# The last layer's input projection and gates, with each operand split in two halves for fp32r

**Profiler page.** How to read it: one execution, slowest core, us unless ns; L and a number is a source line. 1 busy time by engine, 2 the same in 40 slices (tenths; PEclk the granted TensorE clock), 3 DMA queues, 4 the chain that set the end, 5 groups by cost and what they waited for, 6 DMA issues and landing times. The chain is left out here.

```text
span 3620.4 us, 32539 instructions
## 1 busy us (share of the span) xinstructions
PE 2908.5 (80%) x10351; PEld 1705.4 (47%) x10351; DVE 1985.8 (55%) x4972; ACT 823.6 (23%) x1889; POOL 1731.2 (48%) x1580
## 2 busy tenths in 40 slices
PE   5987897969977899667897787788889768877776
PEld 3655676635535566334453232266667633322222
DVE  1213343697686577766556766512435465666663
ACT  1023312124321221212122222111332112222221
POOL 0110000555466566877677777700000177777775
PEclk8988899989888999889999999999999889999999
DMA  7764224987689999999999999943221499999998
GB/s 271 247 222 157 64 79 138 340 279 259 214 291 336 338 391 385 363 350 373 350 375 376 378 352 389 386 135 106 82 64 52 145 363 390 392 379 387 383 398 298
DMA packets 417153, 1020.57 MB, mean 282 GB/s; under 512 B 30674, under 2 KB 199898, under 8 KB 416346
## 3 DMA queue, kind: packets, MB, share of 16 engines
q0 software_dynamic: 232064, 847.35, 62.3%
q1 hardware_dynamic: 184874, 171.15, 14.9%
q10 hardware_dynamic: 48, 0.01, 0.0%
HBM read 1015.25 MB, written 3.15 MB: 281 GB/s over the span
## 5 line engine op out<-in xcount | busy, mean ns | idle before, releaser
L1744 PE MATMUL ps<-v_rows,diag 128*128 128x512 f32 x2672 | 1350.7, 634 | 399.6 <-DMA v_rows<-in_peer_v,chosen 390.7
L1676 POOL DMA_INDIRECT u_rows<-in_peer_u,chosen x768 | 841.2, 1095 | 1275.2 <-DVE chosen L1954 818.9
L1847 DVE CUSTOM_DVE_ANT_0 u_rows<-u_rows,h_rows 128x1024 f32<-128x1024 f32 x768 | 933.9, 1220 | 484.3 <-DMA u_rows<-in_peer_u,chosen 439.9
L1683 POOL DMA_INDIRECT v_rows<-in_peer_v,chosen x768 | 861.0, 1121 | 322.6 <-issue 172.8
L1744 PEld LDWEIGHTS ps<-v_rows,diag 128*128 128x128 f32 x2672 | 486.3, 197 | 1116.4 <-DMA v_rows<-in_peer_v,chosen 725.1
L1447 PE MATMUL ps<-arena 128*128 128x256 f32 x1536 | 370.9, 397 | 30.7 <-DMA arena<-in_w_in 30.6
L1807 ACT ACTIVATE diag<-squares,coef 128x128 f32<-128x128 f32 x668 | 246.5, 397 | 598.3 <-PE ps L1744 421.2
L1447 PEld LDWEIGHTS ps<-arena 128*128 128x128 f32 x1536 | 303.7, 201 | 98.7 <-issue 46.6
L563 PE MATMUL ps<-arena 128*128 128x256 f32 (+1 forms) x896 | 212.4, 395 | 38.3 <-DMA arena<-in_w_in 21.1
L1714 PE MATMUL ps<-h,wq 128*128 128x256 f32 x768 | 191.1, 398 | 23.9 <-ACT h L433 13.4
L563 PEld LDWEIGHTS ps<-arena 128*128 128x128 f32 (+1 forms) x896 | 170.4, 193 | 82.2 <-issue 31.0
(11 more groups left out here) (290 smaller groups left out, 2807.9 us busy)
## 6 DMA issues: line engine op xcount, KB each, us to landing
arena<-in_w_in SPq DMA_DIRECT2D x78, 1024.0 KB, 6.1
arena<-in_ada_w POOLq DMA_DIRECT2D x40, 1024.0 KB, 6.0
wq<-in_peer_wq SPq DMA_DIRECT2D x48, 512.0 KB, 9.9
arena<-in_w_branch SPq DMA_DIRECT2D x24, 512.0 KB, 3.8
arena<-in_w_out SPq DMA_DIRECT2D x12, 1024.0 KB, 7.6
u_rows<-in_peer_u,chosen POOLq DMA_INDIRECT x768, 6.6
v_rows<-in_peer_v,chosen POOLq DMA_INDIRECT x768, 6.6
ada_w<-in_ada_w SPq DMA_DIRECT2D x4, 2048.0 KB, 14.1
```

Source lines behind the costliest of these rows:

```text
L1676: nc.gpsimd.indirect_dma_start(x.us[:, n % self.RU, :], None, self.u_rows, bass.IndirectOffsetOnAxis(x.chosen[:, w, q:q + 1], 0)).then_inc ...
L1683: nc.gpsimd.indirect_dma_start(x.vs[:, v % self.RV, :], None, self.v_rows, bass.IndirectOffsetOnAxis(x.chosen[:, w, q:q + 1], 0)).then_inc ...
L1744: ins = nc.tensor.matmul(m.ps[:, half, :], x.dg[:, (self.nth[v] - 1) % self.DIAG, :], x.vs[:, v % self.RV, half * BANK:(half + 1) * BANK], ...
L1847: nc.vector.tensor_tensor_reduce(u, u, x.ht, 1.0, 0.0, ALU.mult, ALU.add, x.dots[:, at:at + 1]).then_inc(self.u_dotted, 1)
```

**Timings so far.**

- time, median of 3 runs: 3637.22 us (3627.18 to 3646.88)
- the profiled execution: time, span: 3622.2 us, 3620.4 us
- mean granted TensorE clock: 0.931
- TensorE matmul busy: 2908.5 us (80%)
- VectorE busy: 1985.8 us (55%)
- GpSimd busy: 1731.2 us (48%)
- ScalarE busy: 823.6 us (23%)

**Reference program.**

```python
pl = modulate(xl, norm1, sh1_l, sc1_l) @ w_in                      # (256, 1024) @ (1024, D_IN)
a_l, b_l, m_l, h_l, gate_l = jnp.split(pl, IN_OFFSETS, axis=-1)    # MLA, GQA, mLSTM, Hyena inputs; gate logits
...                                                                # the four mixers: ya_l, yb_l, yc_l, yd_l
xl = xl + g1_l * merge_branches([ya_l, yb_l, yc_l, yd_l], gate_l, w_branch, w_out)
xl = xl + g2_l * peer(modulate(xl, norm2, sh2_l, sc2_l), peer_wq, peer_subkeys, peer_u, peer_v)

def merge_branches(ys, gate_logits, w_branch, w_out):
    gl = gate_logits.reshape(B, L, N_BRANCH, -1)
    acc = jax.nn.sigmoid(gl[:, :, 0]) * (ys[0] @ w_branch[0])
    for i in range(1, N_BRANCH):
        acc = acc + jax.nn.sigmoid(gl[:, :, i]) * (ys[i] @ w_branch[i])
    return acc @ w_out
```

**Patch.** The last layer gets a stage of its own (alone_last in the place of alone). The weights of the projection and of the gates land in a raw ring of two buffers; ScalarE copies a chunk to float32r (the first half), and GpSimd subtracts that from the raw chunk (the second half, also float32r). The normed latents are split likewise once, by ScalarE and VectorE. Each fp32 product becomes three fp32r products, first by first, first by second, and second by first. The raw buffer is free once GpSimd has made the second half, the halves' buffer once the chunk is multiplied. To make room, the gates' memory goes from 32 to 20 slots, two buffers of Hyena move, and the gates are strewn 12, 8 and 14 ticks to the three stretches, before 14, 8 and 12.

```diff
+class Halves:
+    N = 2
+    def __init__(self, nc, sems, w_in, raw, split):
+        self.nc, self.w, self.raw, self.split = nc, w_in.rearrange("(k p) n -> p k n", p=P), raw, split
+        self.rounded, self.rested, *self.ins = sems("w_rounded", "w_rested", "w_in0", "w_in1")
+    def load(self, sp, c, c0, n):
+        if c >= self.N:
+            sp.wait_ge(self.rested, c - self.N + 1)
+        sp.dma_start(self.raw[:, c % self.N, :, 0:n], self.w[:, :, c0:c0 + n]).then_inc(self.ins[c % self.N], 16)
+    def round(self, act, c, n):
+        act.wait_ge(self.ins[c % self.N], 16 * (c // self.N + 1))
+        self.nc.scalar.copy(self.split[:, c % self.N, 0, :, 0:n], self.raw[:, c % self.N, :, 0:n]
+                            ).then_inc(self.rounded, 1)
+    def rest(self, pool, c, n):
+        b = c % self.N
+        pool.wait_ge(self.rounded, c + 1)
+        self.nc.gpsimd.tensor_tensor(self.split[:, b, 1, :, 0:n], self.raw[:, b, :, 0:n],
+                                     self.split[:, b, 0, :, 0:n].bitcast(F32), ALU.subtract).then_inc(self.rested, 1)
+    def halves(self, c, k, at, n):
+        return [self.split[:, c % self.N, half, k, at:at + n] for half in range(2)]
+class HalvedInput(Part):
+    ticks = 2
+    def __init__(self, nc, sems, h, split, normed):
+        self.nc, self.h, self.split, self.normed = nc, h, split, normed
+        self.rounded, self.rested = sems("h_rounded", "h_rested")
+        self.done = [(self.rested, KD)]
+    def scalar(self, act, i):
+        if i == 0:
+            for k in range(KD):
+                act.wait_ge(self.normed, k + 1)
+                self.nc.scalar.copy(self.split[:, 0, k, :], self.h[:, k, :]).then_inc(self.rounded, 1)
+    def vector(self, dve, i):
+        if i == 1:
+            for k in range(KD):
+                dve.wait_ge(self.rounded, k + 1)
+                self.nc.vector.tensor_tensor(self.split[:, 1, k, :], self.h[:, k, :],
+                                             self.split[:, 0, k, :].bitcast(F32), ALU.subtract).then_inc(self.rested, 1)
+    def halves(self, k, x):
+        return [self.split[:, half, k, x] for half in range(2)]
+def by_halves(nc, out, left, right, first, last):
+    nc.tensor.matmul(out, left[0], right[0], start=first, stop=False)
+    nc.tensor.matmul(out, left[0], right[1], start=False, stop=False)
+    return nc.tensor.matmul(out, left[1], right[0], start=False, stop=last)
+class HalvedProjection(Projection):
+    def __init__(self, nc, sems, m, w_in, bias, f, kv, s, gbias, banks, after, w, h):
+        Projection.__init__(self, nc, sems, m, w_in, bias, f, kv, s, True, None, gbias, banks, after)
+        self.hw, self.hh = w, h
+    def sync(self, sp, i):
+        if i == 0:
+            for c in range(2):
+                self.hw.load(sp, c, *self.chunks[c])
+        for c in range(2, len(self.chunks)):
+            if self.first[c - 2] == i:
+                self.hw.load(sp, c, *self.chunks[c])
+    def begun(self, i):
+        return [c for c in range(len(self.chunks)) if (self.first[c - 1] if c >= 1 else 0) == i]
+    def gpsimd(self, pool, i):
+        for c in self.begun(i):
+            self.hw.rest(pool, c, self.chunks[c][1])
+    def scalar(self, act, i):
+        for c in self.begun(i):
+            if c >= 2:
+                act.wait_ge(self.mult, self.first[c - 1])
+            self.hw.round(act, c, self.chunks[c][1])
+        Projection.scalar(self, act, i)
+    def tensor(self, pe, i):
+        if i >= self.n:
+            return
+        nc, m = self.nc, self.m
+        c, at, n, b, dsts = self.groups[i]
+        if i == 0:
+            self.enter(pe)
+        if self.first[c] == i:
+            pe.wait_ge(self.hw.rested, c + 1)
+        if i >= 2:
+            pe.wait_ge(self.dve_out if i % 2 else self.act_out, (i - 2) // 2 + 1)
+        bank = self.banks[i % 2]
+        gated = n == T + 16
+        if gated:
+            pe.wait_ge(self.bias_in, 16)
+            nc.tensor.matmul(m.ps[:, bank, 0:n], m.sq[0:1, C_ONES, :], self.gbias, start=True, stop=False)
+        for k in range(KD):
+            w = self.hw.halves(c, k, at, n)
+            if b is None:
+                ins = by_halves(nc, m.ps[0:n, bank, 0:T], w, self.hh.halves(k, slice(0, T)), k == 0, k == KD - 1)
+            else:
+                ins = by_halves(nc, m.ps[:, bank, 0:n], self.hh.halves(k, slice(b * P, (b + 1) * P)), w,
+                                k == 0 and not gated, k == KD - 1)
+        ins.then_inc(self.mult, 1)
+class HalvedGates(Gates):
+    def __init__(self, nc, sems, m, w_in, f, sig, banks, after, branches, w, h, proj):
+        Gates.__init__(self, nc, sems, m, w_in, f, None, sig, banks, after, branches)
+        self.hw, self.hh, self.proj, self.at = w, h, proj, len(proj.chunks)
+    def load(self, sp, c):
+        self.hw.load(sp, c + self.at, O_GATE + 256 * c, 256)
+    def sync(self, sp, i):
+        if i == 0:
+            self.load(sp, 0)
+            self.load(sp, 1)
+        if i % 2 == 0 and i >= 2 and i // 2 + 1 < len(STEPS) // 2:
+            self.load(sp, i // 2 + 1)
+    def begun(self, i):
+        return [c for c in ((0, 1) if i == 0 else (i // 2 + 1,) if i % 2 == 0 else ()) if c < len(STEPS) // 2]
+    def gpsimd(self, pool, i):
+        for c in self.begun(i):
+            self.hw.rest(pool, c + self.at, 256)
+    def scalar(self, act, i):
+        for c in self.begun(i):
+            if c >= 2:
+                act.wait_ge(self.mult, 2 * (c - 1))
+            else:
+                act.wait_ge(self.proj.mult, self.proj.first[-1] if c == 0 else self.proj.n)
+            self.hw.round(act, c + self.at, 256)
+        Gates.scalar(self, act, i)
+    def tensor(self, pe, i):
+        if i >= len(STEPS):
+            return
+        nc, m, c = self.nc, self.m, i // 2
+        if i == 0:
+            self.enter(pe)
+        if i % 2 == 0:
+            pe.wait_ge(self.hw.rested, c + self.at + 1)
+        if i >= 2:
+            pe.wait_ge(self.out, i - 1)
+        for k in range(KD):
+            ins = by_halves(nc, m.ps[:, self.banks[i % 2], 0:T], self.hw.halves(c + self.at, k, (i % 2) * P, P),
+                            self.hh.halves(k, slice(0, T)), k == 0, k == KD - 1)
+        ins.then_inc(self.mult, 1)
 HEAD = 48
-    x.tmp, x.zt = cut(arena, at + 6144, 512), cut(arena, at + 6656, 2, T)
+    x.tmp, x.zt = cut(arena, at + 3584, 512), cut(arena, at + 6144, 2, T)
-        alone(nc, m, d, 1, 1, kv, spectra, [])
+        alone_last(nc, m, d, 1, 1, kv, spectra)
+def alone_last(nc, m, d, l, s, kv, spectra):
+    RAW, SIG, X = 9216, 13568, 18688
+    with ExitStack() as ctx:
+        sb = lambda name, shape, dt=F32: ctx.enter_context(sbuf(nc, name, shape, dt))
+        arena, gbias = sb("arena", [P, X + 8752]), sb("gbias", [1, T + 16])
+        h_split, w_split = sb("h_split", [P, 2, KD, T], F32R), sb("w_split", [P, 2, 2, KD, 272], F32R)
+        sems = Sems(nc)
+        f, lo = front_memory(arena), s * T
+        vec, mod = m.vec[l], m.mod[l]
+        ring = cut(arena, RAW, 2, KD, 256)
+        norm = Norm(nc, sems, m, mod, 0, lo, cut(arena, SIG, KD, T), cut(arena, SIG + 2048, T), 4)
+        w = Halves(nc, sems, d["w_in"][l], cut(arena, RAW, 2, KD, 272), w_split)
+        h = HalvedInput(nc, sems, norm.h, h_split, norm.normed)
+        proj = HalvedProjection(nc, sems, m, d["w_in"][l], d["ml_gate_b"][l:l + 1].rearrange("o a h -> o (a h)"), f, kv, s,
+                                gbias[:, :], (0, 1), h.done, w, h)
+        heads = Heads(nc, sems, m, vec, d, l, f, kv, s, True, heads_memory(arena, X), (2, 3), proj.done + h.done)
+        attn = Attention(nc, sems, m, f, kv, s, attention_memory(arena, X), (2, 3, 4), heads.done)
+        conv = Hyena(nc, sems, m, vec, d, f, hyena_memory(arena, 0, X + 2096), spectra, (5, 6, 7), heads.done)
+        lstm = Mlstm(nc, sems, m, vec, f, kv, s, mlstm_memory(arena, X, 2 * s + 2), (2, 3, 4, 5), attn.done + conv.done)
+        branch = Branches(nc, sems, m, d["w_branch"][l], f, cut(arena, X + 6656, 2, 2, 512), cut(arena, X + 4608, KD, T),
+                          cut(arena, 0, 2, T), (6, 7), attn.done + conv.done,
+                          [attn.done, attn.done, lstm.done, conv.done])
+        gates = HalvedGates(nc, sems, m, d["w_in"][l], f, cut(arena, SIG, 20, T), (0, 1), proj.done, branch, w, h, proj)
+        branch.gates = gates
+        merged = Merged(nc, sems, m, mod, d["w_out"][l], branch.acc, ring, lo, (2, 3),
+                        [(branch.acc_done, len(STEPS)), (gates.mult, len(STEPS))] + lstm.done,
+                        [(gates.mult, len(STEPS))])
+        g, b = whole(gates), whole(branch)
+        plan = whole(norm) + whole(h) + whole(proj) + braid(whole(heads), g[:12])
+        plan += braid(whole(attn), whole(conv), g[12:20])
+        plan += braid(whole(lstm), g[20:], b[:16])
+        plan += b[16:] + whole(merged)
+        perform(nc, sems, plan)
```

**Forecast.** TensorE was taken as the main limit from the last layer's norm to its experts. Some 2 us from the projection, net of entry, and 15 us from the gates made 17 us off 3637: 3620 us, range 3588 to 3670.

**Outcome.** New time over old: 1.005, so close to no change.

The change made the kernel slower: 3651.57 us against 3633.2 us (medians of 42 runs each), a ratio of 1.005 with a 95% interval of 1.0037 to 1.0063, about 18 us.

What follows compares the result with a forecast made beforehand.

Steps and rivals of the forecast that it cites:

- the list of what making the halves costs: Per 2048-element chunk: ScalarE rounding about 2.1 us, GpSimd subtraction 3.4 to 6 us, plus the waits for them.
- The gates' 28 us, of which 15 were to stay: Gates between other mixers: 32 steps saving 0.9 us each, 28 us; part lost to VectorE and ScalarE limits, 15 us counted.
- The hole ahead of the gates: Between projection and gates: first chunk split only after the projection's last eviction, keeping most of the 10.76 us TensorE wait.
- The strongest way to slower: Projection and gates: an fp32r product takes 0.217 us, 54 groups lose 1.7 us each, kernel near 3725 us; slower had chance 0.22.
- The entry: Before the first product: TensorE waits 9 to 11 us for eight more copies, one rounding and one subtraction.
- the projection: Inside the projection: 6 us per chunk instead of 7, so 11 chunks give back about 10 us, net some 2 us.
- The new memory and plan: Rival after the result, whole stage: 20 gate slots, new ticks and moved Hyena buffers cost; stage 480 us or more, 0.4% slower.
- ScalarE's roundings: Rival after the result: 27 roundings of 1.9 us hold up ScalarE's queue; without them the stage falls 15 us or more.
- The wait for the halves: Rival after the result: the subtraction's latency is the whole cost; with eight pieces the stage stays within 3 us of 489 us.

**Why the prediction was wrong.**

**The main cause.** The kernel got 18 us slower because GpSimd's subtractions, which make the second halves of the weights, hold up VectorE, which is on the path between the mixers. A subtraction of 128x2048 takes 4.56 us; a VectorE instruction that reads two SBUF operands, or scales one of 128x512 in 0.49 us, and that begins inside it ends only when GpSimd does. In the heads one product of 0.75 us took 3.40 us and ended 0.54 us after GpSimd. From the first latent norm on VectorE was busy 178.4 us for work that takes it 149.6 us. Two runs show the size from either side. In the changed kernel, with GpSimd subtracting one column instead of 2048, the ratio to the kernel before fell from 1.005 to 0.9943, 39 us; that also takes away the waits for the halves. In the kernel with the new memory and plan but fp32 products throughout, 14 subtractions of idle buffers, for which nothing waited, raised the ratio from 0.9987 to 1.008, 34 us. With the subtraction cut into eight pieces, which let VectorE go sooner, the mixers' stretches became 17.9 us shorter in the traces, although the halves took longer to make, and the kernel some 10 us faster.

The Trainium skill states this rule (SBUF — State Buffer, Who interferes with whom): VectorE's second way into SBUF is shared with GpSimd, the one that issues first has it for a whole instruction, and VectorE needs it for two SBUF inputs or in a 2-port mode. The traces agree: the products on two operands and the 128x512 scalings of 0.49 us were held when they began inside a subtraction, the reciprocals on one operand (3.35 and 0.16 us) were not.

**The step that failed: the list of what making the halves costs.** The forecast was 17 us faster, 3620 us; the measured 3651.57 us lies inside its range of 3588 to 3670 us, but on the other side of the kernel before. For each chunk of weights the list had the time of a rounding (about 2.1 us) and of a subtraction (3.4 to 6 us) and who waits for them, and no term for what a subtraction does to an engine that does not wait for it. The forecast counted GpSimd as an idle engine taking on work, and the work brought 28.8 us of VectorE time to the three stretches among whose mixers the gates lie (heads; attention and Hyena; mLSTM). They took 340.9 us, and 317.2 us with the new memory and plan but fp32 products.

**The gates' 28 us, of which 15 were to stay.** The forecast saved 0.9 us in each of 32 gate steps and counted on a good half of it. This term was wrong too, and on the side of the gain. With halves at no cost at all, the three stretches among which the gates lie took 316.9 us against 317.2 us with fp32 products in the same plan: nothing came of it in these two executions, and the timed runs leave room for about 5 us, with a spread of 11. TensorE's busy share had been read as its being the limit (31.5 to 40 us of every 40 from 2480 us on, where the forecast said 35 to 40). In the heads' stretch its busy time fell from 59.25 to 53.98 us and the stretch only from 70.7 to 69.4 us, so most of what bounds it there lies outside TensorE. The forecast had said that where the heads are bound by VectorE part is lost; in these executions it was nearly all, in every stretch.

**The hole ahead of the gates.** TensorE's wait there was forecast to stay near its 10.76 us, and grew to 17.22 us. The weights land about as late after the projection as before (10.6 us for 10.8), and the rounding (1.90 us) and the subtraction (4.5 us) come behind them; the forecast had no term for this, and the stretch grew by 5.0 us.

**What held.** An fp32r product follows the one before it by 0.12 us at the high clock, close to the assumed 0.109 us; a group takes about 2.8 us for 3.5. The strongest way to slower that the forecast named, a product at 0.217 us, did not come about: that distance is seen where the clock is at its lower level after TensorE has idled (0.21 us at a granted clock of 0.50). The entry was forecast to grow by 9 to 11 us and grew by 8.2; the projection was to give back about 10 and gave 8.0. That the sum of these two is next to nothing was right.

**The rivals that fell.** The new memory and plan by themselves gave 0.9987 (0.9965 to 1.001). ScalarE's roundings: with them and without them, at one subtracted column, the ratios are 0.9943 and 0.9946. The wait for the halves: TensorE's waits for GpSimd lie at the entry (15.51 us), ahead of the gates (17.22 us) and in the projection, and none lies in the three stretches of the mixers. Had the halves cost nothing, the kernel would have gained about 20 us, nearly all of it from the projection and the plan.

**What stays open.** How the 28.8 us of holding divide into time on the path and time off it; and how much of the rest comes by TensorE's lower clock after idling. Where GpSimd only ran beside the fp32 kernel, 29.9 us of holding went with 43.0 us of stage in one execution and some 34 us, give or take 12, in the timed runs. So the clock may add to the hold, but no run took it away alone, and the timed runs do not show that it does.

**What to carry to other kernels.**

Before giving elementwise work to an idle GpSimd, look at what VectorE does in the same stretch: if it has instructions on two SBUF operands on the path, each can cost the rest of a GpSimd instruction, and the trace shows it as single VectorE instructions that end with GpSimd's. Shorter GpSimd instructions shorten the hold at a price in total time (eight pieces: 5.8 us for 4.56). And before paying for a faster engine, run the stretch with the saving for free: here one such run showed that the gates' faster products shortened their three stretches by 0.3 us.

**What the hardware showed that was not expected.**

- A hold of VectorE reaches TensorE: it idles behind the held instruction and can return at the lower of its two levels, 1.2 GHz for 2.4. The same rotation took 2.02 us after 5.24 us of idling, at a granted clock of 0.50, and 1.10 us after 0.31 us, at 1.00.
- Even a VectorE instruction on one element per partition is held: 16 subtractions of 128x1 took 728 ns in the mean after the change and 159 ns before, because three of them took 2.6 to 3.8 us.
- GpSimd took 3.63 us for 2048 elements when it added a tile to itself, and 4.56 us when it subtracted one tile from another.
- The granted clock of one stretch with the same products differed between kernels: the mLSTM's took 160.0 us at 0.84 with roundings on ScalarE and 145.6 us at 0.93 without, in one execution each. Whether the roundings or the execution made the difference is not shown. A stage's length in one execution is to be read with its clock.
